# One feed-forward of a 1-layer streaming encoder on 8 cores: a new hand-written order of its head, and the down operands made ahead of the next weight sums

## The chip, the cores and the metric

The kernel runs on the 8 cores of one Trainium2 chip (two dies of four cores). Times are device microseconds of the slowest core. A profile is one execution recorded on all cores; its page is that of the slowest core, here core 7. The engines are TensorE (PE; its weight loads are PEld), VectorE (DVE), ScalarE (ACT), GpSimd (POOL) and SyncE (SP, which issues most DMAs).

## The reference

One layer over 1024 prompt tokens and 8 x 16 sample tokens, D_MODEL = 1024, D_FF = 2816, all float32:

```python
def swiglu(x, w_gate, w_up, w_down):
    return (jax.nn.silu(x @ w_gate) * (x @ w_up)) @ w_down
...
x = x + 0.5 * swiglu(rms_norm(x, w['ffn1_norm']), w['ffn1_w_gate'], w['ffn1_w_up'], w['ffn1_w_down'])
h = rms_norm(x, w['mix_norm'])
...
x = x + 0.5 * swiglu(rms_norm(x, w['ffn2_norm']), w['ffn2_w_gate'], w['ffn2_w_up'], w['ffn2_w_down'])
```

Between the two feed-forwards stand sparse attention and a gated DeltaNet, whose code is the same before and after. Only the first feed-forward is changed.

## The kernel before

Every core computes the first feed-forward for all 1040 tokens that it holds: eight tiles of 128 tokens and one of 16. It is the function `ffn_all` (line 463) and the first 784 of the profile's 1470 us.

**Seven products.** For a block of 128 columns of D_FF, `w_gate` and `w_up` with their two K-halves are four 512-column quarters A11, A12 (gate) and A21, A22 (up), and the tokens stand in pairs of tiles. Seven products of sums take the place of eight plain ones (Winograd's form of Strassen). The weight side of the seven is A11, A12, S2, S1, S3, S4, A22 (the numbers `C_A11` to `C_A22`); S1, S3, S2, S4 are sums that GpSimd makes (`sum_of`, L783). The token side is planes of B11, B21, the four sums T1, T3, T2, T4, and B22. Each operand is used as a high part (rounded on ScalarE) and a low part (the rest, on VectorE or GpSimd), and a product is three matmuls for each of four k: 12 matmuls for one (c, r), where round r = 0 has four tiles and r = 1 the other four and the small tile (L1050).

**The loop.** There are NF = 22 blocks. In block n TensorE runs 14 products in the order A11, A12, S2, S1, S3, S4, A22, each for r = 0 and 1, and then, for n below 20, `down_proj(n)` (L231): 16 outputs m of three 512-column matmuls each and two for the small tile (L1072). In block n, among other things:
- ScalarE rounds the weights (`split`, L635), copies banks out (`keep`, L654), takes silu (`take_silu`, L659), rounds the products (`keep_product`, L667, for r = 1 also L671) and rounds the down weights (`split_down`, L645).
- VectorE makes the lows of the weights (`low`, L861), adds banks into kept parts (`join`, L874), multiplies (`take_product`, L885; for half 1 both inputs are in SBUF, for half 0 one is in PSUM), makes the rests of the products (`keep_rest`, L891, L897), the low of the down weights (L866) and adds the down products into x (`add_down`, L909, L912).
- GpSimd makes four sums for block n + 1 as soon as the quarters have landed.

At the end of block n VectorE's order before is: `join(S4,0)`, `join(S4,1)`, `low(n+1, S2)`, the four products and rests interleaved, `low(n+1, S1)`, then the 18 steps of `add_down(n)`. Each `down_proj` output m goes to one of six banks; these lines hold the wait for a bank:

```python
if m >= 6:
    pe.wait_ge(added, NO * n + m - 5)
```

so output m = 6 waits for the first add, and the first output waits for `keep_rest(n, 1, 0)`.

**The head.** Up to `down_proj(0)` the order of all engines is written out by hand. Nine tiles of x are loaded, squared and scaled (L603, L829), turned through TensorE (`turn`, L1013), and their high and low parts and sums made: highs on ScalarE (L615, L621, L625), lows of B11, B21, B22 and the sums T1 to T4 on VectorE (L835, L850 to L856), the lows of the sums on GpSimd (L793). Two of the four temporaries of the sums lie in the buffer that the down weights use later, so `load_down(0)` (L577) on SyncE waits for all 20 lows of the sums (`t_low`), and the quarters of block 1 (L570) are issued behind it on the same queue. One count per semaphore was valid for whole pairs of tiles: `formed` 7 a pair, `b_high` 7 a pair, `t_low` 4 a pair.

## Time and profile before

| What | us |
|---|---|
| timed runs (3) | 1548.52 median, 1461.47 lowest, 1552.29 highest |
| the profiled execution's own time | 1471.78 |
| its span, core 7 (slowest of 8) | 1470.0 |
| spans of the eight cores | 1451.3 to 1470.0 |
| mean granted TensorE clock of the cores | 0.952 to 0.973 |
| TensorE busy (matmuls), core 7 | 1334.9 (91%) |
| VectorE, ScalarE, GpSimd busy | 1036.4, 597.2, 405.6 |

The span runs from the first to the last instruction of a core; the time is 1.8 us longer. Granted clock 1.0 is 2.4 GHz, 0.5 is 1.2 GHz. A row of the order of time has the start, the length, the engine, the line of the kernel, the operation, the tiles (out <- in), and in brackets how long the engine had been idle and what released it.

### The profile page before, as it was taken

How to read it: one execution, taken by the hardware profiler on the slowest of the kernel's cores; microseconds unless marked ns; L12 is line 12 of the kernel's file. 1: busy time of each engine (PE TensorE's matmuls, PEld its weight loads, DVE VectorE, ACT ScalarE, POOL GpSimd, SP SyncE). 2: the span in 40 equal slices, each digit the busy share in tenths (PEclk: the TensorE clock that was granted, in tenths of full speed). 3: DMA queues.
4: the chain of work that ended last, by engine and by line, in shares of the span. 5: the costliest groups of instructions: out<-in, count | busy, mean ns of one | idle time of the engine just before them, and what ended most of it. 6: DMA issues, size and time to landing. Idle time of an engine off the chain costs nothing. (4 is left out here: it accounts for less than half of the span.)

```text
span 1470.0 us, 24915 instructions; the slowest of 8 cores (1451.3 to 1470.0 us)
## 1 busy us (share of the span) xinstructions
PE 1334.9 (91%) x9047; PEld 1232.4 (84%) x9047; DVE 1036.4 (71%) x1933; ACT 597.2 (41%) x1204; POOL 405.6 (28%) x542
## 2 busy tenths in 40 slices
PE   3799999999999999999999988998898798989997
PEld 3688888888888898888898976998767688879996
DVE  5577777777766677777755636689844587688976
ACT  6533322222333323332243433666564224356655
POOL 5521111111111122111111000667502676313320
PEclk9899999999999999999998877799989999999998
DMA  5111111111111111111111033222303212267873
GB/s 161 44 58 49 45 44 44 44 44 44 44 51 51 50 59 44 49 46 44 44 37 63 1 126 103 86 78 67 101 9 126 78 32 55 68 196 241 269 237 117
DMA packets 61851, 115.72 MB, mean 79 GB/s; under 512 B 20105, under 2 KB 26249, under 8 KB 61474
## 3 DMA queue, kind: packets, MB, share of 16 engines
q1 hardware_dynamic: 60146, 110.51, 24.3%
q10 hardware_dynamic: 1440, 2.43, 0.4%
q8 instruction: 74, 1.21, 0.3%
q0 software_dynamic: 144, 1.18, 0.2%
q14 instruction: 47, 0.39, 0.1%
HBM read 108.63 MB, written 5.46 MB: 78 GB/s over the span
## 5 line engine op out<-in xcount | busy, mean ns | idle before, releaser
L1050 PE MATMUL ffn_bank<-ffn_planes_b,ffn_wc 128*128 128x264 f32 x1848 | 254.2, 287 | 4.9 <-DVE ffn_part L874 2.9
L231 PE MATMUL ffn_bank<-o_d,o_a 128*128 128x512 f32 x960 | 229.0, 397 | 25.2 <-issue 25.2
L1050 PEld LDWEIGHTS ffn_bank<-ffn_planes_b,ffn_wc 128*128 128x128 f32 x1848 | 238.7, 191 | 5.5 <-DVE ffn_wc L861 3.1
L231 PEld LDWEIGHTS ffn_bank<-o_d,o_a 128*128 128x128 f32 x960 | 180.6, 190 | 69.2 <-issue 28.7
L861 DVE TENSOR_TENSOR ffn_wc<-ffn_quarter,ffn_wc 128x512 fp32r<-128x512 f32 x129 | 109.4, 848 | 125.8 <-ACT ffn_wc L635 125.8
L783 POOL TENSOR_TENSOR ffn_s<-ffn_quarter 128x512 f32<-128x512 f32 x22 | 28.4, 1290 | 582.8 <-DMA ffn_quarter<-in_ffn_up 548.4
L1050 PE MATMUL ffn_bank<-ffn_planes_a,ffn_wc 128*128 128x256 f32 x1320 | 176.4, 284 | 0.0
L912 DVE SCALAR_TENSOR_TENSOR o_x<-ffn_bank,o_x 128x512 f32<-128x512 f32 x280 | 171.6, 680 | 0.2
L1050 PEld LDWEIGHTS ffn_bank<-ffn_planes_a,ffn_wc 128*128 128x128 f32 x1320 | 167.2, 192 | 0.0
L654 ACT COPY ffn_part<-ffn_bank 128x256 f32<-128x256 f32 (+1 forms) x132 | 49.6, 376 | 288.9 <-PE ffn_bank L1050 286.0
L635 ACT CAST ffn_wc<-ffn_quarter 128x512 fp32r<-128x512 f32 x132 | 81.9, 622 | 57.0 <-PE ffn_bank L1050 53.1
L231 PE MATMUL sp_p_kv<-h_hT,sp_w_hi 128*128 128x352 f32 (+1 forms) x384 | 97.6, 339 | 4.1 <-DVE sp_w_lo L1736 3.3
L254 PE MATMUL mf_p<-mf_h_hl,ea_w_hi 128*128 128x288 f32 x352 | 91.2, 340 | 1.1 <-DVE mf_h_hl L3186 1.1
L198 DVE TENSOR_TENSOR ea_w_lo<-ea_raw,ea_w_hi 128x1024 fp32r<-128x1024 f32 x60 | 80.2, 1337 | 10.1 <-ACT ea_w_hi L3095 6.7
L874 DVE TENSOR_TENSOR ffn_part<-ffn_part,ffn_bank 128x256 f32<-128x256 f32 (+1 forms) x132 | 55.4, 420 | 40.2 <-PE ffn_bank L1050 39.9
L659 ACT ACTIVATE ffn_part<-ffn_part 128x256 f32<-128x256 f32 x88 | 37.1, 422 | 104.7 <-DVE ffn_part L874 104.5
L254 PE MATMUL mf_p<-mf_h_hl,ea_w_lo 128*128 128x144 f32 x352 | 76.3, 237 | 0.0
L1664 POOL TENSOR_TENSOR lt_convT<-lt_convT,sp_products 128x1040 f32<-128x1040 f32 x24 | 65.2, 2715 | 39.8 <-ACT sp_products L1578 37.5
L231 PEld LDWEIGHTS sp_p_kv<-h_hT,sp_w_hi 128*128 128x128 f32 x384 | 71.3, 203 | 5.1 <-DVE sp_w_lo L1736 3.9
L3095 ACT CAST ea_w_hi<-ea_raw 128x1024 fp32r<-128x1024 f32 x52 | 54.6, 1052 | 35.4 <-PE mf_p L254 35.4
L254 PEld LDWEIGHTS mf_p<-mf_h_hl,ea_w_hi 128*128 128x128 f32 x352 | 65.5, 191 | 1.2 <-DVE mf_h_hl L3186 1.2
L254 PEld LDWEIGHTS mf_p<-mf_h_hl,ea_w_lo 128*128 128x128 f32 x352 | 65.4, 193 | 0.0
(457 smaller groups left out, 2818.3 us busy)
## 6 DMA issues: line engine op xcount, KB each, us to landing
ea_raw<-in_w_last SPq DMA_DIRECT2D x60, 512.0 KB, 4.8
qk_w_mix<-in_w_mix SPq DMA_DIRECT2D x33, 512.0 KB, 4.0
ffn_quarter<-in_ffn_up SPq DMA_DIRECT2D x44, 256.0 KB, 3.0
ffn_quarter<-in_ffn_gate SPq DMA_DIRECT2D x44, 256.0 KB, 2.6
xT<-in_ffn_down SPq DMA_DIRECT2D x22, 512.0 KB, 4.2
mf_raw_d<-in_ffn_down SPq DMA_DIRECT2D x44, 256.0 KB, 5.3
o_x<-in_x SPq DMA_DIRECT2D x7, 512.0 KB, 11.3
lower_d<-dl_low ACTq DMA_DIRECT2D x9, 256.0 KB, 2.4
```

The costliest lines, as they stand in the source:

```text
L198: pool_or_vector.tensor_tensor(self.w_lo[:, b % self.slots], early.raw[:, b % early.slots], self.w_hi[:, b % self.slots].bitcast(F32), ALU ...
L231: mm = nc.tensor.matmul(out, stationary(k)[a], moving(k)[b], start=(start and at == 0 and i == 0), stop=(stop and 3 * at + i == n - 1))
L254: mm = nc.tensor.matmul(bank[:, 0:n], part, moving[:, 0:n], start=(start and i == 0), stop=(stop and i == 1))
L635: nc.scalar.copy(wc[:, ring(n, c), 0], source(c)).then_inc(w_high, 1)
L654: nc.scalar.copy(kept_in(c, r), bank[(Z if c == C_S1 else Y)[r]][:, 0:RAN[r]]).then_inc(kept, 1)
L659: nc.scalar.activation(where, where, ACT.Silu).then_inc(silu_done, 1)
L861: nc.vector.tensor_tensor(wc[:, ring(n, c), 1], source(c), wc[:, ring(n, c), 0].bitcast(F32), ALU.subtract).then_inc(w_low, 1)
L874: nc.vector.tensor_tensor(where, where, bank[other[r]][:, 0:RAN[r]], ALU.add).then_inc(joined, 1)
L912: nc.vector.scalar_tensor_tensor(out=xs, in0=out[0:rows(t), :], scalar=0.5, in1=xs, op0=ALU.mult, op1=ALU.add).then_inc(added, 1)
L1050: mm = nc.tensor.matmul(out, wc[:, ring(n, c), low, k], b[:, k], start=(fresh and k == 0 and i == 0), stop=(k == KD // 2 - 1 and i == 2), ...
L1664: nc.gpsimd.tensor_tensor(convT[:, i, 0:TOK], convT[:, i, 0:TOK], product, ALU.add).then_inc(conv_done, 1)
L3095: nc.scalar.copy(w_hi[:, b % SLOTS], early.raw[:, b % early.slots]).then_inc(w_high, 1)
```

## The change

It changes `ffn_all` alone, and no operation's work. In the loop, the ScalarE copy and the VectorE rest of each product follow that product directly, `take_product(n,1,0)` and `keep_rest(n,1,0)` stand ahead of `join(n,S4,1)`, and the high and low of S2 of the next block come behind all of them, ahead of those of S1. In the head, the operations of ScalarE, VectorE, GpSimd and TensorE up to `down_proj(0)` stand in a new order, single ones in place of groups by pair; the tables `FORMED`, `HIGHS`, `LOWS`, `B12_KEPT` hold the order in which three engines count, and each wait looks its number up there (`formed_by`, `high_by`, `low_by`, `b12_by`). SyncE issues x tiles 0 to 3 ahead of the first weight quarters, and the gain vector is loaded by ScalarE's queue. `split(1,A11)` and `low(1,A11)` move ahead of `take_silu(0,S4,0)` and `join(0,S3,0)`; `low(1, ...)` of the others move in between the adds of block 0. In `turn` and `product` a bank is waited for by the readers that it has (`free_of`).

```diff
@@ -429,10 +429,38 @@
 PAIR_OF_TILES = [(0, 2), (1, 3), (NTP,), (4, 6), (5, 7)]
 TILES = [t for pair in PAIR_OF_TILES for t in pair]
 SAMPLES = 2
-LAST_PAIR = (1, 4)
+FORMED = [("lo11", 0), ("lo21", 0), ("T1", 0), ("T3", 0), ("T2", 0), ("T4", 0), ("T1", 1), ("lo22", 0), ("T3", 1),
+          ("T2", 1), ("lo22", 1), ("T4", 1), ("lo11", 1), ("lo21", 1), ("lo11", 3), ("T1", 3), ("lo22", 3),
+          ("T2", 3), ("T3", 3), ("T4", 3), ("lo21", 3), ("T1", 2), ("lo22", 2), ("T2", 2), ("lo11", 2), ("T4", 2),
+          ("lo21", 2), ("lo11", 4), ("lo21", 4), ("T3", 2), ("T1", 4), ("lo22", 4), ("T2", 4), ("T3", 4), ("T4", 4)]
+HIGHS = [("11", 0), ("21", 0), ("22", 0), ("T1", 0), ("T3", 0), ("11", 1), ("T2", 0), ("T4", 0), ("22", 1),
+         ("21", 1), ("T1", 1), ("T2", 1), ("21", 2), ("T3", 1), ("T4", 1), ("11", 3), ("21", 3), ("22", 2),
+         ("22", 3), ("T1", 3), ("T3", 3), ("T2", 3), ("T4", 3), ("11", 2), ("21", 4), ("11", 4), ("T2", 2),
+         ("T1", 2), ("T4", 2), ("22", 4), ("T1", 4), ("T3", 2), ("T2", 4), ("T3", 4), ("T4", 4)]
+LOWS = [("T1", 0), ("T3", 0), ("T2", 0), ("T4", 0), ("T1", 1), ("T2", 1), ("T4", 1), ("T3", 1), ("T3", 3), ("T1", 3),
+        ("T4", 3), ("T2", 3), ("T2", 2), ("T1", 2), ("T1", 4), ("T2", 4), ("T4", 4), ("T3", 4), ("T4", 2), ("T3", 2)]
+B12_KEPT = [0, 1, 3, 2, 4]
+PAIRS_OF_ROUND = ((0, 1), (2, 3, 4))
+SAME_TEMPS = {1: 0, 3: 1, 4: 3}
...
+def formed_by(*what):
+    return max(FORMED.index(w) for w in what) + 1
+
+
+def high_by(*what):
+    return max(HIGHS.index(w) for w in what) + 1
+
+
+def low_by(*what):
+    return max(LOWS.index(w) for w in what) + 1
+
+
+def b12_by(p):
+    return B12_KEPT.index(p) + 1
...
@@ -576,15 +604,10 @@
                     sp.wait_ge(t_low, 4 * len(PAIR_OF_TILES))
                 sp.dma_start(raw_d, w_down[bass.ts(n, P), :]).then_inc(d_in, 16)
 
-            load_x(TILES[0])
-            sp.dma_start(gain_b[:], gain.rearrange("(a d) -> a d", a=1).to_broadcast([P, D])).then_inc(gain_in, 16)
-            load_x(TILES[1])
-            load_x(TILES[2])
-            load_quarter(0, A21)
-            load_quarter(0, A22)
-            load_quarter(0, A11)
-            load_x(TILES[3])
-            load_quarter(0, A12)
+            for t in TILES[:4]:
+                load_x(t)
+            for q in (A21, A22, A11, A12):
+                load_quarter(0, q)
             for t in TILES[4:]:
...
+            def keep_b12(p):
                 act.wait_ge(turned, sum(2 * len(q) for q in PAIR_OF_TILES[:p]) + (2 if p == SAMPLES else 3))
-                if p:
-                    act.wait_ge(t_low, 4 * p)
+                if p in SAME_TEMPS:
+                    act.wait_ge(t_low, low_by(("T3", SAME_TEMPS[p])))
                 nc.scalar.copy(temp(p, 2), quadrant(p, 0, 1)).then_inc(b12_kept, 1)
-                high_of_turned(p, C_S4)
-                for c, i, after in ((C_S1, 0, 3), (C_S3, 2, 4), (C_S2, 1, 5), (C_A22, 3, 6)):
-                    act.wait_ge(formed, 7 * p + after)
-                    nc.scalar.copy(put(p, c, 0), temp(p, i)).then_inc(b_high, 1)
+
+            def high_of_sum(p, c):
+                name, i = {C_S1: ("T1", 0), C_S2: ("T2", 1), C_S3: ("T3", 2), C_A22: ("T4", 3)}[c]
+                act.wait_ge(formed, formed_by((name, p)))
+                nc.scalar.copy(put(p, c, 0), temp(p, i)).then_inc(b_high, 1)
 
...
-            split(0, C_S4)
             keep(0, C_S2, 1)
             split(0, C_A22)
             keep(0, C_S1, 1)
+            split(1, C_A11)
             take_silu(0, C_S4, 0)
+            split_down(0)
             keep_product(0, 1, 0)
-            split_down(0)
             keep_product(0, 0, 0)
-            split(1, C_A11)
-            split(1, C_A12)
             take_silu(0, C_S4, 1)
-            split(1, C_S2)
             keep_product(0, 1, 1)
             keep_product(0, 0, 1)
+            split(1, C_A12)
+            split(1, C_S2)
             split(1, C_S1)
...
@@ -750,13 +804,13 @@
                     split(n + 1, C_A11)
                     split(n + 1, C_A12)
                 take_silu(n, C_S4, 0)
+                keep_product(n, 1, 0)
                 take_silu(n, C_S4, 1)
+                keep_product(n, 1, 1)
+                keep_product(n, 0, 0)
+                keep_product(n, 0, 1)
                 if more:
                     split(n + 1, C_S2)
-                for half in (1, 0):
-                    for r in range(2):
-                        keep_product(n, half, r)
-                if more:
                     split(n + 1, C_S1)
...
-                    nc.gpsimd.tensor_tensor(put(p, c, 1), temp(p, i), put(p, c, 0).bitcast(F32), ALU.subtract).then_inc(t_low, 1)
+            def low_of_sum(p, c):
+                name, i = {C_S1: ("T1", 0), C_S2: ("T2", 1), C_S3: ("T3", 2), C_A22: ("T4", 3)}[c]
+                pool.wait_ge(b_high, high_by((name, p)))
+                nc.gpsimd.tensor_tensor(put(p, c, 1), temp(p, i), put(p, c, 0).bitcast(F32), ALU.subtract).then_inc(t_low, 1)
 
             sum_of(0, C_S1)
             sum_of(0, C_S3)
-            low_of_sums(0)
             low_of_head(C_A11)
             sum_of(0, C_S2)
+            low_of_sum(0, C_S1)
...
+            low(1, C_A11)
             join(0, C_S3, 0)
             join(0, C_S4, 0)
             take_product(0, 1, 0)
+            take_product(0, 0, 0)
+            split_down(0)
+            join(0, C_S3, 1)
             keep_rest(0, 1, 0)
-            split_down(0)
-            take_product(0, 0, 0)
             keep_rest(0, 0, 0)
-            low(1, C_A11)
-            join(0, C_S3, 1)
-            low(1, C_A12)
             join(0, C_S4, 1)
-            low(1, C_S2)
             take_product(0, 1, 1)
             take_product(0, 0, 1)
             keep_rest(0, 1, 1)
+            add_down(0, (0, 1))
             keep_rest(0, 0, 1)
+            add_down(0, (2, 3))
+            low(1, C_A12)
+            add_down(0, (4, 5))
+            low(1, C_S2)
+            add_down(0, (6, 7))
             low(1, C_S1)
-            add_down(0)
+            add_down(0, (8, 9))
+            add_down(0, (10, 11))
+            add_down(0, (12, 13))
+            add_down(0, (14, 15))
+            add_down(0, (16, 17))
             for n in range(1, NF):
...
@@ -977,24 +1091,30 @@
                 if more:
                     low(n + 1, C_A12)
                 join(n, C_S4, 0)
+                take_product(n, 1, 0)
+                keep_rest(n, 1, 0)
                 join(n, C_S4, 1)
+                take_product(n, 1, 1)
+                keep_rest(n, 1, 1)
+                take_product(n, 0, 0)
+                keep_rest(n, 0, 0)
+                take_product(n, 0, 1)
+                keep_rest(n, 0, 1)
                 if more:
                     low(n + 1, C_S2)
-                take_product(n, 1, 0)
-                take_product(n, 1, 1)
-                keep_rest(n, 1, 0)
-                take_product(n, 0, 0)
-                keep_rest(n, 1, 1)
-                take_product(n, 0, 1)
-                keep_rest(n, 0, 0)
-                keep_rest(n, 0, 1)
-                if more:
                     low(n + 1, C_S1)
                 if n < DOWNS:
                     add_down(n)
...
                     if m >= 6:
                         pe.wait_ge(added, NO * n + m - 5)
                     elif m < 2:
-                        pe.wait_ge(*((added, NO * (n - 1) + m + 13) if n else (formed, 35)))
+                        if n:
+                            pe.wait_ge(added, NO * (n - 1) + m + 13)
+                        else:
+                            free_of(4, True, m == 1)
...
-            for i in range(5):
-                turn(i)
-            for at, (c, r) in enumerate(HEAD_ORDER):
-                product(0, c, r)
-                if at < 2:
-                    turn(5 + at)
-                if at == 3:
-                    turn(7)
-                    turn(8)
+            turn(0)
+            turn(1)
+            turn(2)
+            turn(3)
+            turn(4)
+            turn(5)
+            turn(6)
+            product(0, C_A11, 0)
+            product(0, C_A12, 0)
+            turn(7)
+            product(0, C_S2, 0)
+            turn(8)
+            product(0, C_S1, 0)
+            product(0, C_A11, 1)
+            product(0, C_A12, 1)
+            product(0, C_S2, 1)
+            product(0, C_S1, 1)
+            product(0, C_S3, 0)
+            product(0, C_S4, 0)
+            product(0, C_A22, 0)
+            product(0, C_S3, 1)
+            product(0, C_S4, 1)
+            product(0, C_A22, 1)
             down_proj(0)
```

## Rows read from the trace of the kernel before

**Rows 1.** Busy time by stretch of core 7: stretch, length, busy (count) per engine, clock
```profile
0.00:78.20 78.20, 42.56 (x240) 38.84 (x241) 46.75 (x78) 42.81 (x91) 41.47 (x36) 0.90 0.32 103
78.20:740.00 661.80, 636.59 (x4259) 582.26 (x4258) 480.83 (x864) 199.46 (x464) 105.13 (x77) 1.00 0.14 47
```

**Rows 2.** Groups of instructions, 78.24 to 740 us: busy, mean ns | idle before
```profile
L231 PE MATMUL ffn_bank<-o_d,o_a 128*128 128x512 f32 x960 | 229.0, 397 | 25.2 <-issue 25.2
```

**Rows 3.** Order of time in block n = 9: start, length, engine, line, operation [idle before]
```profile
381.39 0.42 DVE L874 TENSOR_TENSOR ffn_part<-ffn_part,ffn_bank 128x256 f32<-128x256 f32 x1
...
381.85 0.42 ACT L659 ACTIVATE ffn_part<-ffn_part 128x256 f32<-128x256 f32 x1 [1.22 <-DVE ffn_part L874]
...
382.67 1.29 POOL L783 TENSOR_TENSOR ffn_quarter<-ffn_s,ffn_quarter 128x512 f32<-128x512 f32 x1
...
382.87 0.43 DVE L874 TENSOR_TENSOR ffn_part<-ffn_part,ffn_bank 128x264 f32<-128x264 f32 x1 [1.06 <-PE ffn_bank L1050]
...
384.04 1.30 POOL L783 TENSOR_TENSOR ffn_quarter<-ffn_quarter 128x512 f32<-128x512 f32 x1
...
384.11 1.64 PE L1050 MATMUL ffn_bank<-ffn_planes_b,ffn_wc 128*128 128x264 f32 x12
...
384.65 1.24 DVE L861 TENSOR_TENSOR ffn_wc<-ffn_quarter,ffn_wc 128x512 fp32r<-128x512 f32 x1 [1.34 <-ACT ffn_wc L635]
...
385.81 0.75 DVE L885 TENSOR_TENSOR ffn_part<-ffn_part 128x256 f32<-128x256 f32 x2
...
386.25 0.75 ACT L667 CAST o_a<-ffn_part 128x256 fp32r<-128x256 f32 x2 [1.64 <-DVE ffn_part L885]
...
387.22 3.01 PE L231 MATMUL ffn_bank<-o_d,o_a 128*128 128x512 f32 x12 [1.47 <-issue]
...
388.78 0.42 DVE L891 TENSOR_TENSOR o_a<-ffn_part,o_a 128x256 fp32r<-128x256 f32 x1 [0.24 <-ACT ffn_a_s L671]
...
389.91 0.68 DVE L912 SCALAR_TENSOR_TENSOR o_x<-ffn_bank,o_x 128x512 f32<-128x512 f32 x1
```

**Rows 4.** Order of time, 72 to 75 us, a sum and a rest of 256 columns
```profile
72.62 2.06 POOL L783 TENSOR_TENSOR ffn_quarter<-ffn_quarter 128x512 f32<-128x512 f32 x1
...
74.36 0.60 DVE L891 TENSOR_TENSOR o_a<-ffn_part,o_a 128x256 fp32r<-128x256 f32 x1 [0.47 <-ACT o_a L667]
```

**Rows 5.** Order of time in a block with a short idle
```profile
551.92 1.62 POOL L783 TENSOR_TENSOR ffn_quarter<-ffn_s,ffn_quarter 128x512 f32<-128x512 f32 x1
...
552.32 0.94 DVE L874 TENSOR_TENSOR ffn_part<-ffn_part,ffn_bank 128x256 f32<-128x256 f32 x2
...
553.62 1.29 POOL L783 TENSOR_TENSOR ffn_quarter<-ffn_quarter 128x512 f32<-128x512 f32 x1
...
556.80 5.56 PE L231 MATMUL ffn_bank<-o_d,o_a 128*128 128x512 f32 x23 [1.09 <-issue]
```

**Rows 6.** TensorE's order of time: the down projection with the longest idle
```profile
181.38 12.89 PE L231 MATMUL ffn_bank<-o_d,o_a 128*128 128x512 f32 x48 [2.39 <-issue]
```

**Rows 7.** TensorE alone: stretch, length, busy (count), granted clock, DMA share, GB/s
```profile
184.00:186.00 2.00, 2.00 (x6) 0.50 0.01 4
```

**Rows 8.** Order of time, the last turn to the first down projection
```profile
54.44 1.97 PE L1013 MATMUL ffn_bank<-ident,o1h_h 128*128 128x128 f32 x8 [1.09 <-DVE o1h_h L829]
...
62.60 1.75 POOL L793 TENSOR_TENSOR ffn_planes_b<-o1h_t_late,ffn_planes_b 128x512 fp32r<-128x512 f32 x1
...
64.37 0.33 SPq L577 DMA_DIRECT2D xT<-in_ffn_down  x1
...
76.06 2.38 PE L1050 MATMUL ffn_bank<-ffn_planes_b,ffn_wc 128*128 128x264 f32 x12 [2.88 <-DVE ffn_part L874]
...
78.24 12.14 PE L231 MATMUL ffn_bank<-o_d,o_a 128*128 128x512 f32 x48
```

**Rows 9.** Tile ffn_quarter, 60 to 80 us: the landing of its five DMAs
```profile
DMA to landing us min/median/max: 4.6/4.8/4.9
```

**Rows 10.** Order of time, the end of the stage
```profile
782.74 0.16 DVE L897 TENSOR_TENSOR o_a<-ffn_part,o_a 128x8 fp32r<-128x8 f32 x1
```

More of the change, by code:

```diff
@@ L678, in _ @@
             act.dma_start(ident[:], ident_in_d).then_inc(ident_in, 16)
+            act.dma_start(gain_b[:], gain.rearrange("(a d) -> a d", a=1).to_broadcast([P, D])).then_inc(gain_in, 16)
             nc.scalar.preload_act_table(ACT.Sqrt)
-            for i in range(2):
-                square(i)
-                take_root(i)
+            square(0)
+            take_root(0)
+            square(1)
             square(2)
+            take_root(1)
+            square(3)
             high_of_turned(0, C_A11)
+            take_root(2)
@@ L704, in _ @@
-            keep(0, C_A11, 0)
-            high_of_turned(2, C_A11)
+            square(4)
+            high_of_turned(0, C_S4)
+            keep_b12(0)
+            square(5)
+            high_of_sum(0, C_S1)
+            take_root(4)
+            high_of_sum(0, C_S3)
+            take_root(5)
+            high_of_turned(1, C_A11)
+            square(6)
+            high_of_sum(0, C_S2)
+            keep_b12(1)
+            high_of_sum(0, C_A22)
+            high_of_turned(1, C_S4)
+            high_of_turned(1, C_A12)
@@ new lines, in _ @@
+            split(0, C_A12)
+            keep_b12(3)
+            high_of_turned(3, C_S4)
+            split(0, C_S2)
+            keep(0, C_A11, 0)
+            high_of_sum(3, C_S1)
+            split(0, C_S1)
+            take_root(8)
+            keep_b12(2)
+            high_of_sum(3, C_S3)
+            high_of_sum(3, C_S2)
+            high_of_sum(3, C_A22)
+            high_of_turned(2, C_A11)
+            high_of_turned(4, C_A12)
+            high_of_turned(4, C_A11)
+            high_of_sum(2, C_S2)
@@ L713, in _ @@
+            high_of_sum(2, C_S1)
+            keep(0, C_S2, 0)
+            high_of_sum(2, C_A22)
+            take_silu(0, C_A12, 0)
+            keep_b12(4)
+            high_of_turned(4, C_S4)
             keep(0, C_S1, 0)
-            high_of_turned(4, C_A11)
-            high_of_turned(4, C_A12)
-            high_of_sums(4)
+            high_of_sum(4, C_S1)
+            high_of_sum(2, C_S3)
+            split(0, C_S3)
+            high_of_sum(4, C_S2)
             keep(0, C_A11, 1)
-            split(0, C_S3)
+            high_of_sum(4, C_S3)
@@ L719, in _ @@
+            high_of_sum(4, C_A22)
+            split(0, C_S4)
             take_silu(0, C_A12, 1)
-            split(0, C_S4)
             keep(0, C_S2, 1)
@@ L898, in keep_rest, with add_down @@
                 ins.then_inc(act_lo, 1)
-            def add_down(n):
-                for m in range(NO):
+            def add_down(n, outs=range(NO)):
+                for m in outs:
                     t, second = DOWN_ORDER[m // 2], m % 2
@@ L997, in _, with free_of @@
         def _(pe):
+            def free_of(p, second, k_half):
+                if second and not k_half:
+                    pe.wait_ge(b12_kept, b12_by(p))
+                else:
+                    readers = {(0, 0): ("T1", "lo11"), (0, 1): ("T4", "lo21"), (1, 1): ("T2", "T3", "lo22")}[second, k_half]
+                    pe.wait_ge(formed, formed_by(*((name, p) for name in readers)))
             def turn(i):
```

184 lines of the change are left out of this document (111 added, 73 removed).

## The prediction

> **What bounds the kernel now.** I read the busy time by stage first [rows 1]. The stage that the change touches lasts from 0 to 784 us; in its 22-block loop (78.2 to 740) TensorE is busy 636.6 of 661.8 us. So only the other 25 us, and what stands idle in the first 78 us (35.6 of 78.2), can be won. The group of the down products says where the 25 us are [rows 2]: 25.2 us of idle in front of L231, in 19 blocks (n = 1 to 19; 0.72 to 2.39 each, mean 1.33). One block in order of time shows why [rows 3]. The last weight product (`A22`, r = 1) starts at 384.11 and ends at E = 385.75. The first down product needs `keep_rest(1,0)`, which follows `take_product(1,0)`; that starts at 385.81 only, because `low(n+1, S2)` stands ahead of it on VectorE and takes 1.24 us (384.65 to 385.89). Down starts at 387.22, 1.47 after E. Behind it the six banks come round again: m = 6 needs the first add (389.91 + 0.68 = 390.6), and TensorE, at 11.33/16 = 0.708 us an m, asks for it at 387.22 + 4.25 = 391.47. The margin is 0.9 us, so today the adds are just not what ends last.
>
> **Which operation blocks which.** That 1.24 us is not the work: `low` takes 0.69 elsewhere. A GpSimd sum runs 384.04 to 385.34, and the VectorE operation ends 0.55 after it [rows 3]. The same at 256 columns: the sum ends at 74.68 and `keep_rest` (0.42 alone) at 74.96, 0.28 after [rows 4]. A join, with one input in PSUM, runs its plain 0.43 during a sum (382.87) [rows 3]. So VectorE operations with both inputs in SBUF (`low`, `keep_rest`, `take_product` of half 1) end 0.28 (256 columns) or 0.55 (512) after a sum that began before them; the next sum then starts late. The Trainium skill, "SBUF — State Buffer", section "Who interferes with whom", says the same as a rule: a VectorE instruction with two SBUF inputs and a GpSimd instruction that reads SBUF shut each other out for a whole instruction, whoever issued first. By that rule the new loop is slower, as in the forecast below; without it, it would be the faster rival A.
>
> **The loop, step by step.** Now `take_product(1,0)` and `keep_rest(1,0)` come ahead of `join(S4,1)`, every product goes product, ScalarE copy, rest before the next one starts, and `low(n+1, S2)` and `low(n+1, S1)` both stand behind all of it and ahead of the adds. I lay this on the block of [rows 3], with sums ending at 382.6, then back to back. Lengths: 0.42 for 256 columns, 0.41 for the ScalarE copy (0.52 with the copy for the sample rows of r = 1, as 388.78 shows), 0.03 from one engine to the next, 0.34 from one VectorE start to the next without a wait.
> - `take_product(1,0)`: silu ends 382.27, the sum runs to 382.6, so end 382.9. Copy to 383.3. `keep_rest(1,0)` meets the next sum (382.8 to 384.1) and ends at 384.4.
> - So down could start at E: the idle of 1.33 goes, worth 25.2 us over the 19 blocks if nothing took its place.
> - `join(S4,1)` starts at 384.35 instead of 382.87, silu to 385.25, `take_product(1,1)` meets the last sum (384.4 to 385.7): end 386.0. Copy to 386.55, `keep_rest(1,1)` to 387.0.
> - `take_product(0,0)` 387.0, copy, `keep_rest(0,0)`, `take_product(0,1)` 388.2, longer copy, `keep_rest(0,1)` 389.2 to 389.7: 2.7 us, of which VectorE waits for ScalarE about 1.4. Before, the other operations filled these waits (four products from 385.81 to 389.28).
> - `low` S2 and S1, 0.61 each, first add from 390.97, done 391.65.
> TensorE asks for m = 6 at E + 0.05 + 4.25 = 390.05 and gets it at 391.7: the idle of 1.47 becomes one of 1.65 inside the down projection, and m = 6 starts at E + 5.95 against E + 5.72. Plus 0.25 us. The adds (0.61 each) then keep ahead of 0.708, so nothing further waits.
> In the blocks with little idle the sums come earlier [rows 5]: E = 555.66, sums end 553.54 and 554.91, down started at 556.80 (idle 1.09). The same walk: join at 552.32, `take_product(1,0)` ends 553.8, `keep_rest(1,0)` 555.25, `take_product(1,1)` 556.5, `keep_rest(1,1)` 557.5, `keep_rest(0,1)` 560.2, first add done 562.1; m = 6 at E + 6.5 against E + 5.4. Plus 1.1 us. Of the 19 idles, read off TensorE's order of time for L231 (three of them are in [rows 3, 5, 6]), seven are under 1.1 and twelve from 1.38 up: 7 x 1.1 + 12 x 0.25 = +10.7 us.
> Bounds of this term: if no sum ever met these operations, the chain gives m = 6 at E + 4.8, 0.9 earlier than before: 19 x -0.9 = -17 us. If all blocks are like the second, +21 us.
>
> **TensorE's clock.** After an idle of 2.39 us the clock granted fell from 1.0 to 0.5 (from 2.4 to 1.2 GHz) and down took 12.89 in place of 11.33 [rows 6, 7]. Idles from 1.38 to 1.74 in the loop left it alone. The new stalls are 1.65 and 2.2 us. I take one more such fall than now, +1.6 us; bounds 0 and all 19 blocks, 19 x 1.56 = +30.
>
> **The head.** The gain vector moves to ScalarE's queue, the loads of x go ahead of the weight quarters, and the order of everything until down(0) is new. Two things decide, and both hang on GpSimd. Down(0)'s load waits for all 20 lows of the sums; today the last ends at 62.60 + 1.75 = 64.35, 8.0 us after the last turn (54.44 + 1.97) [rows 8]. GpSimd has 32.7 us of work up to there (24 operations at 1.28, 4 at 0.5) and starts near 14.3, so 47 is the earliest and 64.35 (nothing won) the latest. Walking the new order with the durations of the rows, I get the last turn near 51 and the last low near 60.6, 3.7 earlier; the last turn gains more, but the last pair still needs its seven highs and its low chain on three engines. Second, `split(1,A11)` on ScalarE and `low(1,A11)` on VectorE now stand ahead of `join(S3,0)`, for which `A22` r = 0 waits. That quarter is issued 0.5 after down's load (64.37) and lands 4.8 after its issue [rows 8, 9]: 65.9, plus split 0.65, low 0.7, join 0.45: TensorE gets `A22` at 67.6, having been ready near 63. This 4.6 us wait takes the place of the 2.88 before the last product. Four products (5.9 us) follow and about 4 us at half speed cost 2 more, as at 76.06 (2.38 for a product of 1.6, behind an idle of 2.88): down(0) starts at 75.5 instead of 78.24, and runs 0.8 shorter (12.14 against 11.33). Head: -3.5. Bounds: -14 (last low at 50, no clock loss) and +3 (wait grows, last low unmoved).
> Moving the gain load costs nothing: it and x compete for the same transfers in either queue; covering it is the idle before the first turn, and if it came 2 us later the first turn would move by 2.
>
> **The end.** The last block has no adds to hide in: `keep_rest(0,1)` ends 782.74 + 0.16 now [rows 10]; with each product alone and `join(S4,1)` behind `keep_rest(1,0)` I get 784.3. The stage's barrier waits for it: +1.5. Block 20 (no down) changes nothing: `take_product(0,0)`, for which the next product waits, comes at the same time.
>
> **Sum.** +10.7 + 1.6 - 3.5 + 1.5 = +10.3 us on the profiled execution's 1471.78 (span 1470.0), 1482: +0.7%. The three timed runs gave 1461.47 to 1552.29, median 1548.52, 5% above that execution, for one and the same kernel; as a share the sum is 1548.5 x 1.007 = 1559.
>
> **Rivals.**
> A. The cover holds and the sums don't collide: the down operands come early, m = 6 waits only 0.5. 19 x -0.9 - 3.5 + 1.5 = -19 us, 1529 on the median. For it: down's first operands are then ready before E; -0.9 is within reach if VectorE's wait is shorter than at 384.65. Against: four sums in a row fill 14.4 to 20.1 us of each block, exactly under the new operations.
> B. Slower: the bank wait of m = 6 halves TensorE's clock. Place: the down projection; price 1.56 a block; it decides once the stall passes about 2 us. In all blocks: +10 + 28 = +38 us, 1588. For it: 2.39 did it. Against: most of the stalls that I get are 1.65.
> C. The head's order wins much more, the low chain ending near 50: -14 in place of -3.5, and the sum is about 0: 1548. Against: the wait for block 1's first quarter stays.
> D. The new order does nothing, since the first add comes when it did: the loop at 0 and the head at 0, 1550. It is within the forecast's own range.
>
> **Chances.** Forecast with D 0.55, A 0.24, B 0.09, C 0.12. Faster by over 2% (31 us; about what a measurement of this kernel can tell from no change) needs A and C together: 0.07. Slower by over 2% needs most of B, or all blocks like the second with some of B: 0.09. Within 2%: 0.84. The likeliest case's own range is 1545 to 1572; with A and B 1525 to 1582. As the runs of one kernel already lie at 1461 as well as at 1550, the range for the time reaches down to 1450.
>
> **What would show it.** Right: no idle before the first down product of a block, an idle of 1.5 to 2.3 us before m = 6 released by an add (L912) in its place, block period 34.1 to 34.9 instead of 34.05; `keep_rest` or `take_product` of half 1 with lengths over 0.42 under a sum; in the head a TensorE wait of 3 to 6 us before `A22` r = 0 and down(0) near 75.5. Wrong: a period under 33.8; no wait on L912; the wait before `A22` missing or down(0) before 70; granted clock 0.5 in most down projections.

## The result, and the profile after

The changed kernel took 1478.71 us (median of five runs, 1472.72 to 1479.4). Against the kernel before it is at a ratio of **1.01 (95% interval 1.0062 to 1.0138)**: 1% slower. The interval leaves out 1, but the change is under the 2% that counts as one here. The median of before, 1548.52, holds three runs some 6% slower than the two others (1461.47, 1464.09), which alone the comparison uses. The forecast is therefore to be read as +0.7% (1471.78 to 1482 on the profiled execution) against a measured +1.0% and a profiled 1479.11; its time of 1559 us, scaled on that median, is 80 us too high, and 1478.71 lies in its range because the lower end was drawn down to 1450.

The page of the changed kernel, its head and first part (slowest core: core 5; before it was core 7):

```profile
span 1477.3 us, 24927 instructions; the slowest of 8 cores (1464.3 to 1477.3 us)
PE 1323.8 (90%) x9047; PEld 1220.7 (83%) x9047; DVE 1053.0 (71%) x1933; ACT 594.3 (40%) x1204; POOL 410.4 (28%) x542
```

Busy time by stage, the same two stretches as [rows 1]. The second starts with down(0), now at 74.5, and ends at 755, just behind the last of the 20 down projections (before, at 740); the products of blocks 20 and 21 come behind it, so it is not quite the whole of the 22 blocks, as the prediction calls it:

```profile
0.00:74.50 74.50, 38.18 (x240) 35.97 (x241) 45.08 (x78) 40.86 (x90) 41.78 (x35) 0.95 0.37 108
74.50:755.00 680.50, 640.98 (x4252) 582.69 (x4251) 494.61 (x864) 199.67 (x464) 107.33 (x77) 0.99 0.14 45
```

This stretch takes 680.5 us instead of 661.8 with as many matmuls; TensorE idles 39.5 us of it instead of 25. The block period, from one down projection to the next, goes from 34.0 to 34.9 (mean of the cores). The head is 3.7 shorter on these two cores (6.4 as a mean over all eight, 72.1 against 78.5). The group of the down products, which answers to [rows 2], says what ends the idle:

```profile
L231 PE MATMUL ffn_bank<-o_d,o_a 128*128 128x512 f32 x960 | 237.3, 404 | 39.5 <-DVE o_x L992 39.5
L1172 PE MATMUL ffn_bank<-ffn_planes_a,ffn_wc 128*128 128x256 f32 x1320 | 176.8, 284 | 5.6 <-DVE ffn_part L954 5.6
```

Before, 25.2 us of idle stood ahead of the first down product. Now all 39.5 us are a wait for the add (L992, the old L912), that is for a bank, 19 times with a mean of 2.08 (2.07 over all eight cores, where the idle before was 1.30). The second row is a wait of 5.6 us that stood nowhere before: it is `A22`, r = 0, of block 0. Block n = 9 in order of time, to be laid beside [rows 3]:

```profile
383.39 0.69 DVE L941 TENSOR_TENSOR ffn_wc<-ffn_quarter,ffn_wc 128x512 fp32r<-128x512 f32 x1 [0.28 <-ACT ffn_wc L659]
383.41 1.81 POOL L837 TENSOR_TENSOR ffn_quarter<-ffn_quarter 128x512 f32<-128x512 f32 x1
...
385.02 0.48 DVE L965 TENSOR_TENSOR ffn_part<-ffn_part 128x256 f32<-128x256 f32 x1 [0.49 <-ACT ffn_part L683]
...
385.30 1.35 POOL L837 TENSOR_TENSOR ffn_quarter<-ffn_s,ffn_quarter 128x512 f32<-128x512 f32 x1
...
385.97 0.96 DVE L971 TENSOR_TENSOR o_a<-ffn_part,o_a 128x256 fp32r<-128x256 f32 x1 [0.47 <-ACT o_a L691]
...
386.73 1.35 POOL L837 TENSOR_TENSOR ffn_quarter<-ffn_quarter 128x512 f32<-128x512 f32 x1
...
386.83 1.64 PE L1172 MATMUL ffn_bank<-ffn_planes_b,ffn_wc 128*128 128x264 f32 x12
...
387.76 0.61 DVE L965 TENSOR_TENSOR ffn_part<-ffn_part 128x264 f32<-128x264 f32 x1 [0.49 <-ACT ffn_part L683]
...
388.30 4.32 PE L231 MATMUL ffn_bank<-o_d,o_a 128*128 128x512 f32 x18
...
391.60 0.43 DVE L971 TENSOR_TENSOR o_a<-ffn_part,o_a 128x256 fp32r<-128x256 f32 x1 [0.58 <-ACT ffn_a_s L695]
...
392.13 0.69 DVE L941 TENSOR_TENSOR ffn_wc<-ffn_quarter,ffn_wc 128x512 fp32r<-128x512 f32 x1
392.74 0.69 DVE L941 TENSOR_TENSOR ffn_wc<-ffn_s,ffn_wc 128x512 fp32r<-128x512 f32 x1
...
393.34 1.88 DVE L992 SCALAR_TENSOR_TENSOR o_x<-ffn_bank,o_x 128x512 f32<-128x512 f32 x3
...
394.17 1.17 PE L231 MATMUL ffn_bank<-o_d,o_a 128*128 128x512 f32 x4 [1.55 <-DVE o_x L992]
```

The last weight product starts at 386.83; read as in the prediction (start + 1.64), it ends at E = 388.47. Down starts at 388.30, ahead of that end, as the ends of matmuls in a trace are modelled: the idle is gone. `keep_rest(1,0)` (385.97) begins under the sum that runs from 385.30 and lasts 0.96 where 0.42 is its plain length, `take_product(1,1)` (387.76), under the sum from 386.73, lasts 0.61; from there each rest waits 0.47 or 0.58 for ScalarE. The two lows stand ahead of the adds, the first add starts at 393.34, and output m = 6 starts at 394.17 = E + 5.70, after 1.55 us of idle. This block, on this core, has one of the shortest stalls and loses nothing (before, m = 6 was asked for at E + 5.72); as a mean over 19 blocks and eight cores m = 6 goes from E + 5.55 to E + 6.23.

TensorE after three of these idles in its order of time, then its granted clock behind the first of them in stretches of 2 us (stretch, length, busy (count), granted clock, DMA share, GB/s):

```profile
217.89 8.74 PE L231 MATMUL ffn_bank<-o_d,o_a 128*128 128x512 f32 x30 [2.59 <-DVE o_x L992]
...
323.42 8.73 PE L231 MATMUL ffn_bank<-o_d,o_a 128*128 128x512 f32 x30 [2.08 <-DVE o_x L992]
360.03 7.17 PE L231 MATMUL ffn_bank<-o_d,o_a 128*128 128x512 f32 x30 [2.48 <-DVE o_x L992]
```

```profile
218.00:220.00 2.00, 2.00 (x6) 0.64 0.22 83
220.00:222.00 2.00, 2.00 (x6) 0.51 0.00 0
```

The outputs from m = 6 on take 8.74 and 8.73 us behind the first two, with the clock down to 1.2 GHz on the way, and 7.17 behind the third: a fall costs 1.57 us. Before, 0.9 of the 19 down projections of a core did that as a mean over the eight cores (0 to 2); now 5.1 do (4 to 6).

The head in order of time, beside [rows 8], and the landing of its quarters, beside [rows 9]:

```profile
12.80 1.28 DVE L899 SCALAR_TENSOR_TENSOR o1h_h<-o_x,ffn_rstd,o1h_gain_b 128x1024 f32<-128x1024 f32 x1 [4.43 <-DMA o1h_gain_b<-in_ffn_norm]
...
14.23 1.94 PE L1133 MATMUL ffn_bank<-ident,o1h_h 128*128 128x128 f32 x8 [14.23 <-DVE o1h_h L899]
...
47.50 1.04 PE L1133 MATMUL ffn_bank<-ident,o1h_h 128*128 128x128 f32 x8
...
57.73 0.91 POOL L847 TENSOR_TENSOR ffn_planes_b<-ffn_t_small,ffn_planes_b 128x32 fp32r<-128x32 f32 x2
58.66 0.33 SPq L605 DMA_DIRECT2D xT<-in_ffn_down  x1
...
64.28 0.62 ACT L659 CAST ffn_wc<-ffn_quarter 128x512 fp32r<-128x512 f32 x1 [6.24 <-DMA ffn_quarter<-in_ffn_gate]
...
66.10 2.90 PE L1172 MATMUL ffn_bank<-ffn_planes_a,ffn_wc 128*128 128x256 f32 x12 [5.61 <-DVE ffn_part L954]
...
74.52 11.25 PE L231 MATMUL ffn_bank<-o_d,o_a 128*128 128x512 f32 x48
```

```profile
DMA to landing us min/median/max: 5.5/5.7/5.9
```

The last low ends at 58.64 (before 64.35), the weight quarter of block 1 lands 5.7 after its issue, TensorE waits 5.61 for what hangs on it, and down(0) starts at 74.52. VectorE waited 4.43 at the start for the gain vector. At the other end of the stage, beside [rows 10], the next stage's first product waits 3.87 us, 1.3 longer than the 2.56 before (first row before, second row now):

```profile
783.92 1.62 PE L231 MATMUL ps_p_out<-o_d,o_a 128*128 128x512 f32 x3 [2.56 <-PEq L124]
...
799.53 2.04 PE L231 MATMUL ps_p_out<-o_d,o_a 128*128 128x512 f32 x4 [3.87 <-PEq L124]
```

### The profile page after: what moved, and what is told of

It is laid out like the page before. It is cut to its first block and busy times, and to the rows that moved or that the text cites. A ratio compares the mean times of both kernels' runs of the same rounds, so it can differ in the third digit from the quotient of the medians.

```text
span 1477.3 us, 24927 instructions; the slowest of 8 cores (1464.3 to 1477.3 us)
## 1 busy us (share of the span) xinstructions
PE 1323.8 (90%) x9047; PEld 1220.7 (83%) x9047; DVE 1053.0 (71%) x1933; ACT 594.3 (40%) x1204; POOL 410.4 (28%) x542
## 5 line engine op out<-in xcount | busy, mean ns | idle before, releaser
L231 PE MATMUL ffn_bank<-o_d,o_a 128*128 128x512 f32 x960 | 237.3, 404 | 39.5 <-DVE o_x L992 39.5
L992 DVE SCALAR_TENSOR_TENSOR o_x<-ffn_bank,o_x 128x512 f32<-128x512 f32 x280 | 173.9, 682 | 0.3
L941 DVE TENSOR_TENSOR ffn_wc<-ffn_quarter,ffn_wc 128x512 fp32r<-128x512 f32 x129 | 103.2, 800 | 93.2 <-ACT ffn_wc L659 92.8
L198 DVE TENSOR_TENSOR ea_w_lo<-ea_raw,ea_w_hi 128x1024 fp32r<-128x1024 f32 x60 | 80.1, 1336 | 10.3 <-ACT ea_w_hi L3234 8.4
L971 DVE TENSOR_TENSOR o_a<-ffn_part,o_a 128x256 fp32r<-128x256 f32 x88 | 48.1, 547 | 44.1 <-ACT ffn_a_s L695 21.9
L1803 POOL TENSOR_TENSOR lt_convT<-lt_convT,sp_products 128x1040 f32<-128x1040 f32 x24 | 65.6, 2735 | 37.2 <-ACT sp_products L1717 34.9
```

The costliest lines, as they stand in the source:

```text
L198: pool_or_vector.tensor_tensor(self.w_lo[:, b % self.slots], early.raw[:, b % early.slots], self.w_hi[:, b % self.slots].bitcast(F32), ALU ...
L231: mm = nc.tensor.matmul(out, stationary(k)[a], moving(k)[b], start=(start and at == 0 and i == 0), stop=(stop and 3 * at + i == n - 1))
L941: nc.vector.tensor_tensor(wc[:, ring(n, c), 1], source(c), wc[:, ring(n, c), 0].bitcast(F32), ALU.subtract).then_inc(w_low, 1)
L971: ins = nc.vector.tensor_tensor(a[b][:, 1, at:at + PAIRED], made[:, 0:PAIRED], a[b][:, 0, at:at + PAIRED].bitcast(F32), ALU.subtract)
L992: nc.vector.scalar_tensor_tensor(out=xs, in0=out[0:rows(t), :], scalar=0.5, in1=xs, op0=ALU.mult, op1=ALU.add).then_inc(added, 1)
L1803: nc.gpsimd.tensor_tensor(convT[:, i, 0:TOK], convT[:, i, 0:TOK], product, ALU.add).then_inc(conv_done, 1)
```

## The experiments

All ratios are to the kernel before, run on the same chip. "Stage end" is the start of the next stage, as the median of the eight cores: before 782.1, changed kernel 798.1.

**Loop alone, head alone.** The first kernel is the one before with the new order of the loop; the second is the changed one with the old order of the loop.

```diff
 # e1_loop_only, on the kernel before (ScalarE's order likewise)
                 join(n, C_S4, 0)
-                join(n, C_S4, 1)
-                if more:
-                    low(n + 1, C_S2)
                 take_product(n, 1, 0)
-                take_product(n, 1, 1)
                 keep_rest(n, 1, 0)
+                join(n, C_S4, 1)
+                take_product(n, 1, 1)
...
 # e2_head_only, on the changed kernel: the same lines the other way round
```

> The kernel before with only the loop's new order (ScalarE and VectorE, blocks 1 to 21); the head stays as it was. Theory (the loop loses at the wait of output m = 6 for the first add, the head wins): down(0) starts near 78 as before, each later block stalls 1.6 to 2.6 us before m = 6, the block period rises from 34.0 to 34.9 to 35.0, and the time is 14 to 20 us above the kernel before (ratio 1.010 to 1.014). Rival (the loss comes from the new head, for example through the transfers' times): ratio 1.000 and no wait on an add.

> The changed kernel with the old order of the loop; only the head is new. Theory: down(0) starts near 74.5 instead of 78.2, the period is 34.0 again with an idle near 1.3 us before each first down product, and the time is 3 to 6 us below the kernel before (ratio 0.996 to 0.998). Rival (the head shifts the loop's GpSimd sums and the loop gets slower by itself): period above 34.3, ratio 1.00 or more.

Measured: 1.0161 (1.0143 to 1.0179) and 0.9953 (0.9939 to 0.9966), +23.5 and -6.9 us; multiplied 1.0113, the whole change being 1.010. Both are larger than was expected of them (+14 to +20, -3 to -6). The group of the down products, 90 to 745 us, first of the loop alone, then of the head alone:

```profile
L231 PE MATMUL ffn_bank<-o_d,o_a 128*128 128x512 f32 x886 | 218.4, 403 | 36.4 <-DVE o_x L912 36.4
```

```profile
L231 PE MATMUL ffn_bank<-o_d,o_a 128*128 128x512 f32 x912 | 217.0, 397 | 23.8 <-issue 23.8
```

The wait for the add, the clock falls (4.9 a core, against 0.4 with the head alone) and all of the loss come with the loop; the head is a gain of its own. The two parts add up within their intervals.

**The lows behind the adds.** The changed kernel with `low(n+1, S2)` behind the first four adds and `low(n+1, S1)` behind eight:

```diff
-                if more:
-                    low(n + 1, C_S2)
-                    low(n + 1, C_S1)
                 if n < DOWNS:
-                    add_down(n)
+                    add_down(n, range(0, 4))
+                if more:
+                    low(n + 1, C_S2)
+                if n < DOWNS:
+                    add_down(n, range(4, 8))
+                if more:
+                    low(n + 1, C_S1)
+                if n < DOWNS:
+                    add_down(n, range(8, NO))
```

> The changed kernel with one more edit: low(n+1,S2) and low(n+1,S1) move from ahead of the adds to behind the first four and the first eight adds. Theory (m = 6 waits because 1.3 us of lows and their waits stand ahead of the first add): the first add comes about 1.3 us earlier, the stall falls from a mean of 2.08 to 0.7 to 0.9 us, the period from 35.0 to 33.6 to 33.8, and the time is 20 to 25 us below the changed kernel and 2 to 8 us below the kernel before (ratio 0.994 to 0.999). Rival (the adds themselves or TensorE's bank order limit): the stall stays near 2 or moves to a later output, ratio still 1.01.

Measured: 0.9955 (0.9932 to 0.9978), stage end 772.8 (-25 against the changed kernel). TensorE in block 9 and the block behind it:

```profile
381.16 7.62 PE L231 MATMUL ffn_bank<-o_d,o_a 128*128 128x512 f32 x30 [0.24 <-DVE o_x L992]
414.67 5.54 PE L231 MATMUL ffn_bank<-o_d,o_a 128*128 128x512 f32 x22 [0.43 <-DVE o_x L992]
```

The stall before m = 6 goes from a mean of 2.07 to 0.70 over the eight cores, but a part comes back as small waits behind it (7.61 instead of 7.17 from m = 6 on), where a low now delays the next adds. None of the down projections runs into a lower clock any more. 19 x (1.37 - 0.44) = 17.7 and the changed kernel's falls, 5.1 x 1.57 = 8.0, are the 25 us.

**The sums taken away.** The changed kernel with GpSimd's four sums of the loop cut to two columns of each 128 (the rest of each sum is left out, so the output is no longer the layer's):

```diff
-                nc.gpsimd.tensor_tensor(out, left, quarter[:, b], op).then_inc(summed, 1)
+                few = slice(0, 2) if n else slice(0, P)
+                nc.gpsimd.tensor_tensor(out[:, :, few], left[:, :, few], quarter[:, b][:, :, few], op).then_inc(summed, 1)
```

> The changed kernel with GpSimd's four sums of each block after the first made over 2 of 128 columns in place of all (left out: the rest of those weight sums), so that they last some tenths of a microsecond. Theory (sums and the VectorE operations with two SBUF inputs shut each other out, about 1.2 to 1.6 us of the chain): keep_rest and take_product last their plain 0.42 everywhere, the stall before m = 6 falls to 0.4 to 0.7 us, the period to 33.3 to 33.6, ratio 0.985 to 0.992 against the kernel before. Rival (no collision; the handshakes between ScalarE and VectorE alone make the chain): stall 1.6 or more, ratio 1.005 or more.

Measured: 0.9877 (0.9862 to 0.9892), stage end 763.0. Groups of 90 to 745 us, the down products and `keep_rest`:

```profile
L231 PE MATMUL ffn_bank<-o_d,o_a 128*128 128x512 f32 x912 | 218.2, 394 | 14.9 <-DVE o_x L993 14.9
...
L972 DVE TENSOR_TENSOR o_a<-ffn_part,o_a 128x256 fp32r<-128x256 f32 x80 | 34.1, 426 | 42.0 <-ACT ffn_a_s L695 22.0 <-ACT o_a L691 18.9 <-ACT o_a L699 1.1
```

The same group in the changed kernel, same stretch:

```profile
L971 DVE TENSOR_TENSOR o_a<-ffn_part,o_a 128x256 fp32r<-128x256 f32 x76 | 42.5, 560 | 39.9 <-ACT ffn_a_s L695 21.9 <-ACT o_a L691 18.0
```

Without the sums a rest takes 426 ns instead of 560, the stall is 0.77 to 0.79 in all blocks but one (0.93) instead of 1.54 to 2.59, and the clock falls in no block. On core 5 of the changed kernel no operation of VectorE or ScalarE in these blocks waited for a sum's result, so it is the overlap in time that this edit removes. The collisions of VectorE with GpSimd's sums cost 1.3 us of a stall as a mean, and 0.77 is what the bare chain leaves, a little more than the 0.4 to 0.7 expected. The Trainium skill, "SBUF — State Buffer", section "Who interferes with whom", states that a VectorE instruction with two SBUF inputs contends with a GpSimd instruction that reads SBUF. This case's trace agrees (426 ns against 560).

**Block 1's first quarter later.** The changed kernel with `split(1,A11)` and `low(1,A11)` behind `split_down(0)`:

```diff
-            split(1, C_A11)
             take_silu(0, C_S4, 0)
             split_down(0)
+            split(1, C_A11)
...
-            low(1, C_A11)
             join(0, C_S3, 0)
...
             split_down(0)
+            low(1, C_A11)
```

> The changed kernel with split(1,A11) on ScalarE behind split_down(0), and low(1,A11) on VectorE behind split_down(0), where they were before; the loop is the changed one. Theory (the 5.6 us wait before product A22 r = 0 is for block 1's first quarter, 5 us after its issue near 59): that wait goes, product A22 r = 0 follows at once, and what is late next is split_down(0) or the rests of block 0; down(0) starts 2 to 4 us earlier than 74.5, near 71 to 72, and the time is 2 to 4 us below the changed kernel (ratio to before 1.006 to 1.012). Rival (the load of the down weights, issued at the same moment, ends down(0)'s start by itself): the wait moves to the first down product and down(0) stays within 1 us of 74.5.

Measured: 1.0098 (1.0077 to 1.012). TensorE at the end of the head:

```profile
65.52 1.96 PE L1172 MATMUL ffn_bank<-ffn_planes_b,ffn_wc 128*128 128x264 f32 x12 [1.83 <-DVE ffn_part L954]
67.28 12.58 PE L231 MATMUL ffn_bank<-o_d,o_a 128*128 128x512 f32 x48
```

The wait before `A22` is gone and down(0) starts at 67.28, 7 us earlier, earlier than foretold; the first down projection then takes 12.58. The stage ends 4.7 us earlier (793.4), but one core has seven clock falls in the loop where the most was six (5.4 as a mean, for 5.1), and the whole kernel shows none of it. The edit is tried again below on a loop without stalls.

**The gain vector back in SyncE's queue**, as its second load:

```diff
-            act.dma_start(gain_b[:], gain.rearrange("(a d) -> a d", a=1).to_broadcast([P, D])).then_inc(gain_in, 16)
...
-            for t in TILES[:4]:
+            load_x(TILES[0])
+            sp.dma_start(gain_b[:], gain.rearrange("(a d) -> a d", a=1).to_broadcast([P, D])).then_inc(gain_in, 16)
+            for t in TILES[1:4]:
                 load_x(t)
```

> The changed kernel with the gain vector loaded on SyncE's queue as the second load, as before. Theory A (the head is bound later than its first turn; the late gain is caught up): the first turn moves from 14.2 back to near 10.4, but down's load for block 0 is issued within 1.5 us of 58.7 and down(0) starts within 1.5 us of 74.5. Theory B (the 3.9 us at the first turn run through to the end): the load is issued near 55 to 56 and down(0) starts near 71; the time falls by 3 to 4 us.

Measured: 1.0098 (1.0076 to 1.0119), the same as the changed kernel. The first and the fourth turn, core 4:

```profile
10.73 1.94 PE L1134 MATMUL ffn_bank<-ident,o1h_h 128*128 128x128 f32 x8 [10.73 <-DVE o1h_h L900]
...
21.35 1.96 PE L1134 MATMUL ffn_bank<-ident,o1h_h 128*128 128x128 f32 x8 [0.25 <-DVE o1h_h L900]
```

The first turn comes at 9.4 instead of 12.3 (means over the cores), the fourth at 19.7 instead of 20.0, down(0) at 71.0 instead of 72.1. The late gain costs the first turn 2.9 us and the fourth 0.3: it is caught up. Even the 1.1 at down(0) is hardly more than chance, as six other profiles with the new head and the late gain have it at 71.2 to 71.9. The head's end goes with the fourth turn and not with the first: over 24 cores of three kernels (before, changed, this one) down's load is issued 36 to 39 us after the fourth turn. What holds that distance was not tried.

**A third order of the loop.** It keeps the early down operand, but fills VectorE's waits as the old order did, and puts the lows between the adds:

```diff
                 join(n, C_S4, 0)
                 take_product(n, 1, 0)
-                keep_rest(n, 1, 0)
                 join(n, C_S4, 1)
+                keep_rest(n, 1, 0)
                 take_product(n, 1, 1)
-                keep_rest(n, 1, 1)
                 take_product(n, 0, 0)
-                keep_rest(n, 0, 0)
+                keep_rest(n, 1, 1)
                 take_product(n, 0, 1)
+                keep_rest(n, 0, 0)
                 keep_rest(n, 0, 1)
 # the lows between the adds, as in e3_adds_first
```

> The changed kernel with a third order of the loop: take_product(1,0) still ahead of join(S4,1) and its rest right behind that join, but the other products and rests interleaved as before, and the two lows behind the first four and the first eight adds. Theory (two costs were bought with the early operand: ScalarE's copies without cover, near 1.4 us a block, and the lows ahead of the adds, 1.3 us): no idle before the first down product, no wait or under 0.3 us before m = 6, block period 32.7 to 33.0 instead of 34.0, time 23 to 29 us below the kernel before (ratio 0.980 to 0.985). Rival (the four GpSimd sums under the chain delay it as much as in the changed kernel): first down product or m = 6 still waits 1 us, period 33.5 or more, ratio 0.99 or more.

Measured: **0.9726 (0.971 to 0.9741)**, 1420.19 against 1460.72 us. The down products, 90 to 745 us, and then one block in order of time:

```profile
L231 PE MATMUL ffn_bank<-o_d,o_a 128*128 128x512 f32 x912 | 214.4, 393 | 0.0
```

```profile
358.22 1.36 POOL L837 TENSOR_TENSOR ffn_quarter<-ffn_quarter 128x512 f32<-128x512 f32 x1
...
358.89 0.96 DVE L971 TENSOR_TENSOR o_a<-ffn_part,o_a 128x256 fp32r<-128x256 f32 x1
359.78 0.42 DVE L965 TENSOR_TENSOR ffn_part<-ffn_part 128x264 f32<-128x264 f32 x1
360.12 0.41 DVE L965 TENSOR_TENSOR ffn_part<-ffn_part,ffn_bank 128x256 f32<-128x256 f32 x1
...
360.33 8.01 PE L231 MATMUL ffn_bank<-o_d,o_a 128*128 128x512 f32 x34
...
362.62 2.48 DVE L992 SCALAR_TENSOR_TENSOR o_x<-ffn_bank,o_x 128x512 f32<-128x512 f32 x4
```

`keep_rest(1,0)` still meets a sum and takes 0.96 (358.89), but the first add now starts 2.3 us after down instead of 5.0, and TensorE doesn't wait at all: no stall, no clock fall, a period of 32.4 us. That is more than was expected of it.

**Which half of it.** The third order with the lows ahead of the adds, as in the changed kernel:

> The changed kernel with the products and rests interleaved, but both lows still ahead of the first add. It prices one of the two costs alone. Theory (interleaving gives back near 1.4 us a block, lows behind the first adds 1.3): the stall before m = 6 falls from a mean of 2.08 to 0.4 to 0.9 us, period 32.7 to 33.3, ratio 0.976 to 0.986. Rival (the lows ahead of the adds are the whole cost, since GpSimd's sums hit the interleaved order as hard): stall above 1.5, ratio above 1.000.

Measured: 0.9802 with a wide interval (0.9737 to 0.9866). In its profile cores 6 and 7 had a granted clock of 0.81 from 75 to 234 us; on the six others no down projection of blocks 1 to 19 met a lower clock, and the stage ends at 752.8 (their median). The down products of core 0, 90 to 745 us:

```profile
L231 PE MATMUL ffn_bank<-o_d,o_a 128*128 128x512 f32 x912 | 218.2, 394 | 6.2 <-DVE o_x L992 6.0
```

The stall is down to 0.3 us a block. Against the changed kernel's stage end, filling the waits alone gives -45 us, moving the lows alone -25, both -55: each removes most of one and the same stall, and TensorE's own work is the floor.

**The old head with the third order**, to see whether the two parts still add up:

```diff
 # e10_old_head_filled: the kernel before; ScalarE's loop order as in the change, VectorE's as in e7_filled
```

> The kernel before with its old head, and the third order of the loop. Theory (head and loop add up): the head alone was worth 0.5% of the kernel before, so the ratio is 0.976 to 0.979, period 32.4, down(0) near 78. Rival (the third order needs the new head): period above 33.

No ratio is on record for it; in its profile (1439.14) the stage ends at 751.0, 31 us ahead of the kernel before, of which the new head takes another 8 (742.7 with both). So the change's head is worth keeping with any loop.

**The best of both, and repeats.** The third order with block 1's quarter later, then both once more on another chip (`e11_filled_again` is `e7_filled`, `e12_quarter_again` is `e8_filled_quarter_later`):

> The third order of the loop (products and rests interleaved, lows between the adds) with block 1's first quarter split behind split_down(0). Theory (in the changed kernel this edit brought down(0) 7 us forward and the gain was lost to falls of the clock in the stalls of the loop, which the third order does not have): down(0) starts near 62 to 63 instead of 68.6, period 32.4, no wait in the loop, and the time is 4 to 7 us below that of the third order alone (ratio to the kernel before 0.967 to 0.970). Rival (the 7 us are given back elsewhere, by block 1's weights coming late): ratio 0.972 to 0.974, with waits of TensorE in block 1.

> The third order of the loop once more, as the yardstick on the same chip for the next run: ratio 0.971 to 0.975, period 32.4.

> The third order of the loop with block 1's first quarter split later, on the same chip as the run before. If the 5.6 us wait of the head is won for good: 3 to 6 us below the run before. If down(0) only starts earlier and waits for its rests and adds inside (stalls of 0.2 to 0.4 us, seen once) at a lower clock: within 2 us of it.

Measured: 0.9705 (0.9644 to 0.9766); then 0.9724 (0.9704 to 0.9744) and **0.9704 (0.9681 to 0.9726)**, 1420.47 and 1417.13 us beside each other. TensorE of the last, end of the head:

```profile
68.02 2.93 PE L231 MATMUL ffn_bank<-o_d,o_a 128*128 128x512 f32 x12
71.93 5.82 PE L231 MATMUL ffn_bank<-o_d,o_a 128*128 128x512 f32 x24 [0.98 <-DVE ffn_a_s L977]
```

Down(0) starts at 63 to 68 on the eight cores. It then waits 0.98 for an operand of its own, as the rests of block 0 are now what comes last. Of the 6.4 us that down(0) starts earlier (mean of the cores), 4.7 stay at the stage's end and 3.3 in the whole kernel; the two intervals overlap, so this last step is likely, not shown. The version is 3% faster than the kernel before and some 4% faster than the changed one.

## Why the prediction was right, and where it was not

- **Where the loop's loss comes from: right.** The idle before the first down product went, and a wait for the first add took its place. The reason was right too: with the sums cut down (e4) the stall is 0.78 instead of 2.07, and m = 6 starts at E + 4.94 as a mean where the walk without collisions gave E + 4.8. Rival A, in which the sums don't collide, would have needed what that kernel had.
- **The stalls' size: off in the long-idle blocks.** Foretold were stalls of 1.65 in the twelve blocks with a long idle before and 2.2 in the seven with a short one, a mean of 1.85. Over the eight cores they are 1.95 and 2.27, a mean of 2.07, and idle rose by 14.5 us instead of 10.7. The walk of block 9 does not carry over to its like: with m = 6 at E + 5.95 it was 0.25 late for core 5's block 9 (E + 5.70), while six other cores have that block at E + 6.35 to 6.55.
- **TensorE's clock: the term that was mis-sized.** "I take one more such fall than now, +1.6 us" became four more, (5.1 - 0.9) x 1.57 = +6.7 us. The step took the one fall at 2.39 [rows 6, 7] and the untouched idles up to 1.74 and set a line near 2 us between them, above most of the stalls that it expected. There is no such line: 2.48 at 360.03 left the clock alone, 2.08 at 323.42 did not. The trace of before already said so on cores that the forecast did not read, here cores 3 and 5 (12.90 holds a fall, 11.33 does not; core 7 itself has an idle of 1.96 without one):

```profile
216.36 12.90 PE L231 MATMUL ffn_bank<-o_d,o_a 128*128 128x512 f32 x48 [1.81 <-issue]
216.91 11.33 PE L231 MATMUL ffn_bank<-o_d,o_a 128*128 128x512 f32 x48 [2.89 <-issue]
```

  Rival B (all blocks) came true in 5 of 19.
- **The head: right sign, half the size.** -3.5 was foretold, 2.7 of it by an earlier start of down(0) and 0.8 by its shorter run. As means of the cores it starts 6.4 earlier and runs 0.8 shorter, -7.2; with the head alone (e2) the whole kernel gains 6.9. The last low ended at 58.64, not 60.6, the product `A22` waited 5.6 rather than 4.6 because the quarter took 5.7 to land and not 4.8, and down(0) came at 74.52 instead of 75.5. This is core 5; other cores started down(0) from 70.1 on, and a single core's walk did not show that spread. Rival C had the direction.
- **The gain load: a step that failed.** "Moving the gain load costs nothing" was wrong where it happens: the gain was there at 12.8 us and the first turn came at 14.23 instead of 10.38. "If it came 2 us later the first turn would move by 2" held, but not for what follows: e6 shows 0.3 left at the fourth turn and at most 1.1 at down(0).
- **The end: right.** +1.3 for +1.5.
- **The sum.** As means of the cores, +14.5 (idle) + 6.7 - 7.2 + 1.3 = +15.3 us at the end of the stage, where +14.4 was measured (+16.0 between the medians), against a forecast of +10.3; the 0.9 left over was not followed. The two errors, a clock term and stalls together 9 us too small and a head nearly 4 us too small, have opposite signs. That the total is nearer than its terms is luck.

## What to carry to other kernels

When an operand is made earlier by finishing each item before the next one starts, count what that does to the engine's own waits: here each product's round trip through ScalarE left VectorE idle for 0.47 or 0.58 us four times, and the first add, not the operand, was what TensorE then stood for. Follow a pipeline of banks one full turn behind the point that is improved; and try the interleaved order together with the early one, as it gave both (0.973 instead of 1.010). Count a possible fall of TensorE's clock with every stall that is made longer, as a chance in every block and not as a line.
